# Layer 1 of a two-layer trunk: the latents' FFN spread over all of the first group's attention, their norm in the second group's

## The chip, the cores and the metric

One Trainium2 chip, all 8 of its cores; each runs the same program on its own part of the batch and nothing is exchanged. The metric is the device time in microseconds of the slowest core, given as the median of several executions. Engines are named as in the profile: PE is TensorE, DVE is VectorE, ACT is ScalarE, POOL is GpSimd and SP is SyncE. PEld is the loading of TensorE's weights.

## The reference

Two layers over 32 context sequences of 256 tokens and two latent sequences of 1024 tokens, width 1024. Layer 0 mixes a convolution module and differential attention; layer 1, the one that matters here, has 16 query heads on 4 key heads of 64, with a learned sink logit, over the whole sequence for context tokens and over a band of 128 tokens each side plus a cached context for latents. Each layer ends with a SwiGLU FFN of 2816 hidden units.

```python
def trunk_layer(x, cond, layer, common, mix, ctx_kv):
    ...
    h = rms_norm(x, norm_g[0]) * (1 + sc1) + sh1
    ...
        mixed, kv = mixer_window_gqa(h, mix, ctx_kv)
    x = x + g1 * rms_norm(mixed, norm_g[1])
    h = rms_norm(x, norm_g[2]) * (1 + sc2) + sh2
    gate, up = jnp.split(h @ w_gu, 2, axis=-1)
    f = (jax.nn.silu(gate) * up) @ w_down
    x = x + g2 * rms_norm(f, norm_g[3])
```

In `mixer_window_gqa` the projection `h @ w_qkv` gives q, k and v, latents' q and k get an axial RoPE, and the result of the attention goes through `w_out`.

## The kernel before

**Tiles.** A core holds 1536 columns (tokens) with the features on the partitions, in three groups: groups 0 and 1 are 512 context tokens each, two whole sequences; group 2 is a window of 512 latent tokens, of which the middle 256 are the core's own. x is kept in fp32 (`xT`), the normalized input in bf16 (`hT`), and sub-layer results in `M`. Weights pass through a ring of 12288 columns in SBUF, filled by POOL's queue in the order of `PIECES`; each piece waits until those that lie where it goes have been used. The program of each engine is written out by hand, in one function for each engine, and all waits are semaphore waits on events by name.

**Generators.** To interleave parts of the work, each engine's function describes a part as a Python generator, one `yield` a unit, and `pull(part, n)` takes n units of it. The same pulls stand in the programs of PE, ACT and DVE. An engine executes its instructions strictly in this order, so where a unit is pulled decides what it stands before and behind. The parts that the change touches:

- `attn1(g)`: the attention of group g = 0, 1 in 32 steps, one head of one sequence each. Step i puts the scores of head i + 2 on PE (L823, two matmuls) and their exponential on ACT (L1009), then, after the `yield` in which other parts are pulled, on odd steps a turn (L431: multiplication by the identity, to bring finished heads back to features on partitions) and then the products with the values (L839, four matmuls). On DVE each odd step has `pair_in` (L1531, a copy of the turned heads to `hT`) and `heads_out` (L1521, L1523, L1527: sink added, reciprocal, product). These four DVE instructions are called a set of heads below.
- `fs = ffn_window()`: the latents' FFN of layer 0, 60 units, of which 30 are left here: a gate or an up chunk each (L399, eight matmuls of 512 columns) for the second half of the hidden units, 22 units, then eight down chunks (L504, eleven matmuls). A gate has a silu on ACT (L1114), an up a product on DVE (L1596), a down an addition on DVE (L1604) and a square on ACT. A last pull after the 30 puts down the three sums of squares that are left.
- `norms(post, pre, g, W, pool)`: a sandwich norm in 22 units. Unit 0 takes the root of the sub-layer's sum of squares (ACT L976, L980); units 1 to 8 add a chunk to x (`added`: DVE L1429, L1431); units 2 to 9 square it (ACT L969) and units 4 to 11 sum the squares with a matmul by ones (PE L394); unit 12 takes the second root; units 13 to 20 scale (`scaled`: DVE L1421) and 14 to 21 shift to bf16 (ACT L987). `ns` is the latents' norm between the layers, `na` and `nb` those of groups 0 and 1 after the mixer of layer 1.
- `ps = proj1(2, ...)`: the latents' QKV projection, 14 units: eight query chunks of 256 columns, two key chunks of 512 (both L399, eight matmuls) and four value tiles (L405). A query or key chunk i also needs a RoPE: ACT copies it to bf16 (L1003), PE swaps its rows by a permutation (L422, `swap`), DVE multiplies the chunk by the cosine (L1537), the swapped chunk by the sine (L1541) and adds both (L1543). The swap of a chunk stands one unit later, behind the matmuls of the next chunk, and so does DVE's part.
- `out_a`, `out_b`, `out_s = mixed_out(1, g, ...)`: the output projection of each group, eight units of eight matmuls (L467), whose result ACT copies out (L991) and squares (L969).
- `attn_s1()`: the latents' attention, 16 steps, scores (L867), three exponentials, two masks on DVE (L1832) and products with the values (L882).

**Banks.** PSUM has eight banks of 512 fp32 columns. A part names the banks that it rotates over, and the first matmul of a new use waits until whoever read the old content last has signalled. For a projected chunk that is the cosine product on DVE, for a swapped one the sine product. The latents' projection rotates over banks 5, 6 and 7, group 0's and 1's output projections have bank 5 alone, and norms sum in bank 6.

**Order around the change.** Group 0's attention: units of `fs` in steps 0 to 21, then ten units of `ns`. Group 1's attention: in steps 0 to 11 the other twelve of `ns` and all of `out_a`, then from step 12 on one unit of `na` and thirteen of `ps`, two steps of three. The latents' attention has `out_b`, two units of `na` a step and, from step 11 on, one of `nb`. On SP the rope tables of layer 1 are loaded, and on POOL the mask, the cached keys and values and the second load of the output weights, after the last addition of `ns`.

## Time and profile before

| | us |
|---|---|
| three runs | 1344.14, 1343.25, 1509.29 |
| median | 1344.14 |
| the profiled execution | 1345.47 |
| span of its slowest core | 1343.9 |
| spans of its eight cores | 1329.1 to 1343.9 |

The profiled execution's own time is 1.6 us more than the span from the first to the last instruction of its slowest core, core 5, on which all rows are read. Its time lies 1.33 us over the median. The profile gives each instruction a start and a duration; durations of neighbours on DVE and ACT overlap a little, so what one costs is best read from one start to the next. The clock is the share of TensorE's full clock of 2.4 GHz that was granted; 0.5 is 1.2 GHz.

### The profile page before, as it was taken

The numbers are of one execution on the slowest core, as the hardware profiler recorded it, in microseconds if no ns is written. First come the engines' busy times: TensorE is split into PE (matmuls) and PEld (weight loads), VectorE is DVE, ScalarE is ACT, GpSimd is POOL, SyncE is SP. The second block draws the span as 40 slices with busy tenths as digits, with TensorE's granted clock in tenths as the row PEclk, the third lists the DMA queues.
The fourth block names the chain that finished last, engine by engine and source line by source line (L and its number), as shares of the span: only waits on it lengthen the run. The fifth ranks groups of instructions, "written<-read, shape, count | busy, mean of one in ns | idle before, by whom it ended". The sixth has DMA issues, their size and how long they took to land.

```text
span 1343.9 us, 21430 instructions; the slowest of 8 cores (1329.1 to 1343.9 us)
## 1 busy us (share of the span) xinstructions
PE 1175.4 (87%) x7570; PEld 586.7 (44%) x7570; DVE 526.1 (39%) x1088; ACT 623.9 (46%) x1181; POOL 93.5 (7%) x178
## 2 busy tenths in 40 slices
PE   1589867898788999999899999968888799999995
PEld 0234433344444444444344454424445365555543
DVE  1223645752753252012257013356675421012248
ACT  2345566646777643211246459446595512221132
POOL 1000001000000101000111011001000010000000
PEclk9979988999889999999899999969888999999998
DMA  9838968354657544450477677626303054324313
GB/s 176 163 92 173 206 115 145 63 96 82 118 103 140 94 69 68 76 94 11 76 123 123 113 139 130 108 50 109 64 2 63 1 100 71 58 50 73 65 35 133
DMA packets 38008, 126.66 MB, mean 94 GB/s; under 512 B 7696, under 2 KB 10896, under 8 KB 31376
## 3 DMA queue, kind: packets, MB, share of 16 engines
q0 software_dynamic: 27104, 103.43, 46.1%
q1 hardware_dynamic: 10800, 21.85, 4.8%
q8 instruction: 64, 1.05, 0.3%
q14 instruction: 40, 0.33, 0.1%
HBM read 217.16 MB, written 11.53 MB: 170 GB/s over the span
## 4 chain that ended last, share of the span: by engine, by line
PE 72%; DMA 9%; DVE 9%; ACT 6%; issue 5%; DVEq 0%; ACTq 0%; SPq 0%; POOLq 0%
PE ps L399 38%; PE ps L504 14%; PE ps L467 5%; PE ps L405 3%; PE ps L394 2%; DVE s_tdve L1429 2%; DMA s_ring<-modw 2%; PE ps L706 2%; DMA s_m<-xt 2%; DMA s_x<-xp 1%; DVE s_x L1431 1%; PE ps L823 1%; DVE s_tdve L1421 1%; DMA v<-s_m 1%; PE ps L603 1%
## 5 line engine op out<-in xcount | busy, mean ns | idle before, releaser
L399 PE MATMUL ps<-s_h,s_ring 128*128 128x512 bf16 (+1 forms) x2736 | 572.8, 368 | 21.5 <-DMA s_ring<-w_in 9.8
L399 PEld LDWEIGHTS ps<-s_h,s_ring 128*128 128x128 bf16 x2736 | 267.5, 99 | 309.8 <-issue 46.7
L1596 DVE TENSOR_TENSOR s_r<-s_tact,ps 128x512 bf16<-128x512 f32 (+1 forms) x114 | 72.4, 636 | 364.9 <-PE ps L399 336.0
L504 PE MATMUL ps<-s_r,s_ring 128*128 128x512 bf16 (+1 forms) x912 | 188.2, 362 | 4.8 <-DMA s_ring<-w_down 4.1
L1114 ACT ACTIVATE s_tact<-ps 128x512 f32<-128x512 f32 (+1 forms) x132 | 73.8, 560 | 227.4 <-PE ps L399 227.2
L991 ACT ACTIVATE s_m<-ps 128x512 f32<-128x512 f32 (+2 forms) x128 | 70.4, 551 | 142.0 <-PE ps L504 74.4
L504 PEld LDWEIGHTS ps<-s_r,s_ring 128*128 128x128 bf16 x912 | 89.3, 98 | 95.9 <-issue 10.2
L394 PE MATMUL ps<-s_sqr,s_ones 128*128 128x512 bf16 (+1 forms) x200 | 71.0, 393 | 36.3 <-ACT s_sqr L969 35.0
L969 ACT ACTIVATE s_sqr<-s_m 128x512 bf16<-128x512 f32 (+1 forms) x104 | 60.4, 593 | 85.8 <-DVE s_m L1604 65.8
L467 PE MATMUL ps<-s_h,s_ring 128*128 128x512 bf16 (+1 forms) x384 | 86.2, 372 | 2.0 <-ACT s_m L991 1.1
L969 ACT ACTIVATE s_sqr<-s_x 128x512 bf16<-128x512 f32 (+1 forms) x96 | 56.7, 608 | 58.4 <-DVE s_x L1431 39.0
L1429 DVE SCALAR_TENSOR_TENSOR s_tdve<-s_m,s_mpar,s_rstd 128x512 f32<-128x512 f32 (+1 forms) x96 | 67.3, 701 | 35.2 <-ACT s_rstd L980 35.0
L1009 ACT ACTIVATE s_m<-ps 128x512 bf16<-128x512 f32 x112 | 62.8, 597 | 25.2 <-PE ps L693 15.5
L1009 ACT ACTIVATE s_r<-ps 128x512 bf16<-128x512 f32 (+1 forms) x112 | 58.7, 565 | 23.2 <-PE ps L823 21.6
L1421 DVE SCALAR_TENSOR_TENSOR s_tdve<-s_x,s_mpar,s_rstd 128x512 f32<-128x512 f32 (+1 forms) x88 | 60.3, 721 | 20.5 <-ACT s_h L987 14.3
L1943 POOL DMA_DIRECT2D s_ring<-w_gu x66 | 34.9, 530 | 473.7 <-PE ps L399 198.1
L1431 DVE TENSOR_TENSOR s_x<-s_x,s_tdve 128x512 f32<-128x512 f32 (+1 forms) x96 | 62.2, 647 | 10.0
L987 ACT ACTIVATE s_h<-s_tdve,s_mpar 128x512 bf16<-128x512 f32 (+1 forms) x88 | 60.2, 700 | 9.5 <-DVE s_tdve L1421 9.2
L467 PEld LDWEIGHTS ps<-s_h,s_ring 128*128 128x128 bf16 x384 | 37.4, 101 | 43.2 <-issue 8.4
L1604 DVE TENSOR_TENSOR s_m<-s_m,ps 128x512 f32<-128x512 f32 (+1 forms) x48 | 30.7, 642 | 64.2 <-PE ps L504 62.0
L414 PE MATMUL ps<-s_sc,s_ring 128*128 128x2 bf16 x768 | 22.9, 164 | 33.9 <-ACT s_sc L1145 14.6
L394 PEld LDWEIGHTS ps<-s_sqr,s_ones 128*128 128x128 bf16 x200 | 19.4, 99 | 67.3 <-issue 53.1
(129 smaller groups left out, 1052.1 us busy)
## 6 DMA issues: line engine op xcount, KB each, us to landing
s_ring<-w_gu POOLq DMA_DIRECT2D x66, 512.0 KB, 6.5
s_ring<-modw POOLq DMA_DIRECT2D x24, 1024.0 KB, 10.6
s_ring<-w_down POOLq DMA_DIRECT2D x48, 352.0 KB, 5.4
s_ring<-w_in POOLq DMA_DIRECT2D x10, 1024.0 KB, 9.9
s_ring<-w_out POOLq DMA_DIRECT2D x8, 1024.0 KB, 9.3
s_x<-xp SPq DMA_DIRECT2D x2, 2048.0 KB, 22.2
s_ring<-w_q POOLq DMA_DIRECT2D x4, 1024.0 KB, 10.2
yT<-s_x SPq DMA_DIRECT2D x16, 256.0 KB, 2.0
```

Source lines behind the costliest of these rows:

```text
L394: e.matmul(bk[:, 0:W], ones_t[:, :], SQ[(key, "sq", c)][:, 0:W], start=c == 0, stop=c == 7).then_inc(*PE_DONE.mark(*ev))
L399: m = e.matmul(out, wv[:, k, c0:c0 + 128], h[:, k, s0:s0 + W], start=k == 0, stop=k == 7)
L467: m = e.matmul(bk[:, 0:W], wv[:, k, (c % 4) * 128:(c % 4 + 1) * 128], hT[:, g, k, 0:W], start=k == 0, stop=k == 7)
L504: m = e.matmul(bk[:, 0:W], wv[:, j, :], hid(l, j, g, W), start=j == 0, stop=j == JH - 1)
L969: e.activation(out=buf[:, 0:W], in_=src, func=AF.Square, bias=0.0, scale=1.0).then_inc(*ACT_DONE.mark((key, "sq", c)))
L991: e.activation(out=out, in_=src, func=AF.Copy, bias=0.0, scale=1.0).then_inc(*ACT_DONE.mark(*marks, ("free", ev)))
L1009: e.activation(out=p[:, 0:W], in_=PS[key][:, 0:W], func=AF.Exp, bias=0.0, scale=0.125).then_inc(*ACT_DONE.mark(pkey, ("free", key)))
L1114: e.activation(out=t[:, 0:W], in_=PS[key][:, 0:W], func=AF.Silu, bias=0.0, scale=1.0).then_inc(*ACT_DONE.mark(key + ("silu",), ("free", key)))
L1421: e.scalar_tensor_tensor(t[:, 0:W], x, par(l, n, c, g), RS[(key, "rstd")][:, 0:W], ALU.mult, ALU.mult).then_inc(*DVE_DONE.mark((key, "t", ...
L1429: e.scalar_tensor_tensor(t[:, 0:W], M[:, g, c, 0:W], par(l, 2 if kind == "m" else 5, c, g), RS[(key, "rstd")][:, 0:W], ALU.mult, ALU.mult) ...
L1431: e.tensor_tensor(xT[:, g, c, x0:x0 + W], xT[:, g, c, x0:x0 + W], t[:, 0:W], ALU.add).then_inc(*DVE_DONE.mark(("x", key, c), ("free", (key ...
L1596: e.tensor_tensor(hid(l, j, g, W), TA[ks][:, 0:W], PS[ku][:, 0:W], ALU.mult).then_inc(*DVE_DONE.mark(("hid", l, g, j), ("free", ku), ("fre ...
```

## The change

The pulls in the loops over `attn1(0)`, `attn1(1)` and `attn_s1()` are rewritten, in the same way for PE, ACT and DVE; nothing else is. Group 0's attention gets one unit of `fs` in each of its 32 steps and none of `ns`. Group 1's gets all 22 units of `ns`, three in two steps, in steps 0 to 14, with `out_a`; then, in steps 15 to 31, nine units of `na`, one every other step, and all fourteen of `ps`, in every step but 19, 24 and 29. The latents' attention gets one unit of `na` a step instead of two. The projection `ps` has banks 5 and 7 instead of 5, 6 and 7; `na` now sums in bank 6 beside it. PE's part:

```diff
-        pa, pb, ps = proj1(0, (0, 1, 2, 3, 4, 5)), proj1(1, (0, 1, 2, 3, 4, 5)), proj1(2, (5, 6, 7))
+        pa, pb, ps = proj1(0, (0, 1, 2, 3, 4, 5)), proj1(1, (0, 1, 2, 3, 4, 5)), proj1(2, (5, 7))
...
         for i, _ in enumerate(attn1(0)):
-            if i < 22:
-                pull(fs, 1 if i % 3 else 2)
-            else:
-                pull(fs, 1 if i == 22 else 0)
-                pull(ns, 1)
+            pull(fs, 1)
...
         for i, _ in enumerate(attn1(1)):
-            if i < 12:
-                pull(ns, 1)
+            if i < 15:
+                pull(ns, 1 if i % 2 else 2)
                 pull(out_a, 1)
             else:
-                pull(na, 1 if i == 12 else 0)
-                pull(ps, 1 if i % 3 else 0)
+                pull(na, 1 if i % 2 else 0)
+                pull(ps, 0 if i % 5 == 4 else 1)
...
         for i, _ in enumerate(attn_s1()):
             pull(out_b, 1)
-            pull(na, 2)
+            pull(na, 1)
             pull(nb, 1 if i >= 11 else 0)
```

ACT's and DVE's parts read the same; on DVE the setting of ones and the wait for the rope tables, which stood at step 12, stand at step 15. The engines' order at three places, as it is built. In the rows shown the lines of the changed kernel are lower by 8 on DVE (L1421 there is `added`, L1413 `scaled`); on PE they are the same.

PE at the beginning of group 0's attention, before (L399 are gate and up chunks, L823 scores, L839 products with the values; the number behind ps is the bank):

```order
L399 MATMUL ps5<-s_h,s_ring 128x512 x8
L399 MATMUL ps6<-s_h,s_ring 128x512 x8
L839 MATMUL ps2<-s_r1 128x65 x4
L823 MATMUL ps1<-s_r1 128x256 x2
L399 MATMUL ps7<-s_h,s_ring 128x512 x8
L839 MATMUL ps2<-s_r1 128x65 x4
L823 MATMUL ps0<-s_r1 128x256 x2
L399 MATMUL ps5<-s_h,s_ring 128x512 x8
L839 MATMUL ps3<-s_r1 128x65 x4
L823 MATMUL ps1<-s_r1 128x256 x2
L399 MATMUL ps6<-s_h,s_ring 128x512 x8
L399 MATMUL ps7<-s_h,s_ring 128x512 x8
```

The same place in the changed kernel:

```order
L399 MATMUL ps5<-s_h,s_ring 128x512 x8
L839 MATMUL ps2<-s_r1 128x65 x4
L823 MATMUL ps1<-s_r1 128x256 x2
L399 MATMUL ps6<-s_h,s_ring 128x512 x8
L839 MATMUL ps2<-s_r1 128x65 x4
L823 MATMUL ps0<-s_r1 128x256 x2
L399 MATMUL ps7<-s_h,s_ring 128x512 x8
L839 MATMUL ps3<-s_r1 128x65 x4
L823 MATMUL ps1<-s_r1 128x256 x2
L399 MATMUL ps5<-s_h,s_ring 128x512 x8
```

Two chunks stood together in every third step; now one stands in each.

PE in the middle of the latents' projection, before (L399 a query chunk, L422 the swap of the chunk before it):

```order
L823 MATMUL ps1<-s_r1 128x256 x2
L399 MATMUL ps5<-s_h,s_ring 128x256 x8
L422 MATMUL ps6<-s_m,s_permb 128x256
L431 MATMUL ps4<-s_identb,s_ob 128x128 x2
L839 MATMUL ps2<-s_r1 128x65 x4
L823 MATMUL ps0<-s_r1 128x256 x2
L839 MATMUL ps3<-s_r1 128x65 x4
L823 MATMUL ps1<-s_r1 128x256 x2
L399 MATMUL ps7<-s_h,s_ring 128x256 x8
L422 MATMUL ps5<-s_r1,s_permb 128x256
```

The same place in the changed kernel:

```order
L399 MATMUL ps7<-s_h,s_ring 128x256 x8
L422 MATMUL ps5<-s_r1,s_permb 128x256
L839 MATMUL ps2<-s_r1 128x65 x4
L823 MATMUL ps1<-s_r1 128x256 x2
L399 MATMUL ps7<-s_h,s_ring 128x256 x8
L422 MATMUL ps5<-s_m,s_permb 128x256
L431 MATMUL ps4<-s_identb,s_ob 128x128 x2
L839 MATMUL ps2<-s_r1 128x65 x4
L823 MATMUL ps0<-s_r1 128x256 x2
L399 MATMUL ps7<-s_h,s_ring 128x256 x8
L422 MATMUL ps5<-s_r1,s_permb 128x256
```

Before, a swap goes to the bank that its own chunk held and the next chunk to another; now every query chunk goes to bank 7 and every swap to bank 5.

DVE at the same place, before (L1537, L1541 and L1543 are a RoPE, L1531 to L1527 a set of heads):

```order
L1531 CAST s_h<-ps4 128x256
L1521 TENSOR_TENSOR s_den<-ps3,s_sinkt 128x4
L1523 RECIPROCAL s_den<-s_den 128x4
L1527 TENSOR_TENSOR s_ob<-ps3,s_den 128x2x2x64
L1537 TENSOR_TENSOR s_tdve<-ps7,s_m 128x256
L1541 TENSOR_TENSOR s_tdve<-ps7,s_m 128x256
L1543 TENSOR_TENSOR s_m<-s_tdve 128x256
L1531 CAST s_h<-ps4 128x256
L1521 TENSOR_TENSOR s_den<-ps2,s_sinkt 128x4
L1523 RECIPROCAL s_den<-s_den 128x4
```

And in the changed kernel (L1529, L1533 and L1535 are the RoPE, L1421 and L1423 an addition of `na`):

```order
L1529 TENSOR_TENSOR s_tdve<-ps7,s_m 128x256
L1533 TENSOR_TENSOR s_tdve<-ps5,s_m 128x256
L1535 TENSOR_TENSOR s_m<-s_tdve 128x256
L1421 SCALAR_TENSOR_TENSOR s_tdve<-s_m,s_mpar1,s_rstd 128x512
L1423 TENSOR_TENSOR s_x<-s_x,s_tdve 128x512
L1529 TENSOR_TENSOR s_tdve<-ps7,s_m 128x256
L1533 TENSOR_TENSOR s_tdve<-ps5,s_m 128x256
L1535 TENSOR_TENSOR s_m<-s_tdve 128x256
L1523 CAST s_h<-ps4 128x256
L1513 TENSOR_TENSOR s_den<-ps2,s_sinkt 128x4
L1515 RECIPROCAL s_den<-s_den 128x4
L1519 TENSOR_TENSOR s_ob<-ps2,s_den 128x2x2x64
```

A residual addition of group 0 now stands ahead of every other RoPE.

## Rows read from the trace of the kernel before

**Rows 1.** The page, part 1: busy us, share of the span, instructions

```profile
PE 1175.4 (87%) x7570; PEld 586.7 (44%) x7570; DVE 526.1 (39%) x1088; ACT 623.9 (46%) x1181; POOL 93.5 (7%) x178
```

**Rows 2.** Windows A to E: length, busy PE, PEld, DVE, ACT, POOL, clock, DMA

```profile
796.50:869.60 73.10, 71.64 (x426) 33.75 (x425) 22.74 (x59) 52.76 (x65) 8.45 (x16) 1.00 0.74 130
869.60:894.15 24.55, 12.72 (x88) 5.39 (x87) 18.08 (x43) 12.10 (x22) 0.53 (x1) 0.64 0.46 101
894.15:922.59 28.44, 25.57 (x161) 11.79 (x159) 10.99 (x30) 20.46 (x38) 4.30 (x7) 0.95 0.37 63
922.59:961.95 39.36, 30.55 (x256) 19.11 (x255) 24.68 (x74) 16.79 (x34) 1.61 (x3) 0.91 0.53 87
961.95:1014.40 52.45, 41.66 (x353) 23.29 (x353) 39.78 (x95) 42.79 (x88) 0.53 (x1) 0.82 0.07 12
```

**Rows 3.** Timeline of VectorE in stretch B: start, us, instruction

```profile
875.89 0.74 DVE L1429 SCALAR_TENSOR_TENSOR s_tdve<-s_m,s_mpar,s_rstd 128x512 f32<-128x512 f32 x1
876.74 0.69 DVE L1431 TENSOR_TENSOR s_x<-s_x,s_tdve 128x512 f32<-128x512 f32 x1
877.34 0.75 DVE L1429 SCALAR_TENSOR_TENSOR s_tdve<-s_m,s_mpar,s_rstd 128x512 f32<-128x512 f32 x1
...
878.80 0.41 DVE L1531 CAST s_h<-ps 128x256 bf16<-128x256 f32 x1
...
880.02 0.74 DVE L1429 SCALAR_TENSOR_TENSOR s_tdve<-s_m,s_mpar,s_rstd 128x512 f32<-128x512 f32 x1
```

**Rows 4.** Timeline of TensorE: three in stretch A, two in C

```profile
801.55 0.28 PE L839 MATMUL ps<-s_r 128*128 128x65 bf16 x4
...
802.09 1.90 PE L399 MATMUL ps<-s_h,s_ring 128*128 128x512 bf16 x8
803.83 0.28 PE L839 MATMUL ps<-s_r 128*128 128x65 bf16 x4
...
903.77 1.89 PE L467 MATMUL ps<-s_h,s_ring 128*128 128x512 bf16 x8 [0.18 <-ACT s_m L991]
...
906.50 1.89 PE L467 MATMUL ps<-s_h,s_ring 128*128 128x512 bf16 x8 [0.18 <-ACT s_m L991]
```

**Rows 5.** Timeline of VectorE in stretch D

```profile
936.15 0.41 DVE L1537 TENSOR_TENSOR s_tdve<-ps,s_m 128x256 f32<-128x256 f32 x1
937.20 0.42 DVE L1541 TENSOR_TENSOR s_tdve<-ps,s_m 128x256 f32<-128x256 f32 x1 [0.63 <-PE ps L422]
...
938.07 0.42 DVE L1531 CAST s_h<-ps 128x256 bf16<-128x256 f32 x1
...
939.28 0.41 DVE L1537 TENSOR_TENSOR s_tdve<-ps,s_m 128x256 f32<-128x256 f32 x1
```

**Rows 6.** Timeline of TensorE in stretch D

```profile
922.59 1.05 PE L399 MATMUL ps<-s_h,s_ring 128*128 128x256 bf16 x8
923.47 0.28 PE L431 MATMUL ps<-s_identb,s_ob 128*128 128x128 bf16 x2
...
936.82 0.27 PE L422 MATMUL ps<-s_m,s_permb 128*128 128x256 bf16 x1 [1.33 <-DVE s_tdve L1537]
```

**Rows 7.** Groups of ScalarE, 796.5 to 870: busy us, mean ns, idle

```profile
L1009 ACT ACT_TABLE_LOAD x11 | 14.1, 1283 | 2.0 <-PE ps L823 1.9
```

**Rows 8.** Timeline of VectorE in stretch E, two scalings

```profile
996.89 1.41 DVE L1421 SCALAR_TENSOR_TENSOR s_tdve<-s_x,s_mpar,s_rstd 128x512 f32<-128x512 f32 x2
```

**Rows 9.** Timeline of TensorE in stretch E, two successive steps

```profile
985.20 1.90 PE L467 MATMUL ps<-s_h,s_ring 128*128 128x512 bf16 x8
...
988.20 1.90 PE L467 MATMUL ps<-s_h,s_ring 128*128 128x512 bf16 x8
```

**Rows 10.** Windows, same columns as rows 2, around the fall of the clock

```profile
871.30:878.30 7.00, 3.59 (x37) 1.92 (x37) 4.57 (x10) 4.09 (x8) 0.00 (x0) 0.88 1.05 220
878.30:892.00 13.70, 6.91 (x43) 3.00 (x43) 11.72 (x29) 5.57 (x10) 0.00 (x0) 0.50 0.13 27
```

**Rows 11.** Timeline of POOL's queue, one weight piece

```profile
867.14 0.53 POOL L1943 DMA_DIRECT2D s_ring<-w_out  x1 [9.00 <-PE ps L394]
```

More of the change, by code:

```diff
@@ L1350, in act_program @@
         for i, _ in enumerate(attn1(0)):
-            if i < 22:
-                pull(fs, 1 if i % 3 else 2)
-            else:
-                pull(fs, 1 if i == 22 else 0)
-                pull(ns, 1)
+            pull(fs, 1)
         na = norms(("m", 1, 0), ("b", 1, 0), 0, 512)
@@ L1358, in act_program @@
         for i, _ in enumerate(attn1(1)):
-            if i < 12:
-                pull(ns, 1)
+            if i < 15:
+                pull(ns, 1 if i % 2 else 2)
                 pull(out_a, 1)
             else:
-                pull(na, 1 if i == 12 else 0)
-                pull(ps, 1 if i % 3 else 0)
+                pull(na, 1 if i % 2 else 0)
+                pull(ps, 0 if i % 5 == 4 else 1)
         ns = norms(("m", 1, 2), ("b", 1, 2), 2, 256)
@@ L1368, in act_program @@
             pull(out_b, 1)
-            pull(na, 2)
+            pull(na, 1)
             pull(nb, 1 if i >= 11 else 0)
@@ L1856, in dve_program @@
         for i, _ in enumerate(attn1(0)):
-            if i < 22:
-                pull(fs, 1 if i % 3 else 2)
-            else:
-                pull(fs, 1 if i == 22 else 0)
-                pull(ns, 1)
+            pull(fs, 1)
         na = norms(("m", 1, 0), ("b", 1, 0), 0, 512)
@@ L1864, in dve_program @@
         for i, _ in enumerate(attn1(1)):
-            if i < 12:
-                pull(ns, 1)
+            if i < 15:
+                pull(ns, 1 if i % 2 else 2)
                 pull(out_a, 1)
             else:
-                if i == 12:
+                if i == 15:
                     e.memset(v1[2][:, :, :, 64:66], 1.0).then_inc(*DVE_DONE.mark(("vones1", 2)))
                     w.wait_ge(*ready(("rope", 1)))
-                pull(na, 1 if i == 12 else 0)
-                pull(ps, 1 if i % 3 else 0)
+                pull(na, 1 if i % 2 else 0)
+                pull(ps, 0 if i % 5 == 4 else 1)
         ns = norms(("m", 1, 2), ("b", 1, 2), 2, 256)
@@ L1877, in dve_program @@
             pull(out_b, 1)
-            pull(na, 2)
+            pull(na, 1)
             pull(nb, 1 if i >= 11 else 0)
```

## The prediction, made before the changed kernel was run

> **What bounds the kernel now.** I first read the page's busy times: TensorE is busy 1175.4 us, 87% of the span [rows 1], so the question is where its idle time lies. The cores are within 15 us of each other, so the profiled one stands for all. I cut the part that the change touches at TensorE's own instructions [rows 2]. A is steps 0 to 21 of group 0's attention with all thirty remaining units of the latents' FFN: 73.10 us, PE busy 71.64. B is steps 22 to 31, with the first half of the latents' norm beside them: 24.55 us, PE busy 12.72, clock 0.64. C is steps 0 to 11 of group 1's attention with the rest of that norm and group 0's output projection: 28.44 us. D is its last steps with the latents' QKV projection: 39.36 us, PE busy 30.55. E is the latents' attention: 52.45 us, PE busy 41.66, clock 0.82. Together 217.90 us with 35.8 us in which TensorE does nothing. B is bound by VectorE: its timeline [rows 3] runs without a gap, two residual adds (1.45 us each, from 875.89 to 877.34, a scaling and an addition) and one set of heads (1.22 us, 878.80 to 880.02), so that two steps take 4.1 us, while a bare step costs TensorE only 0.54 us (801.55 to 802.09 [rows 4]). D is a chain through VectorE as well [rows 5]: the cosine product at 936.15, TensorE's swap at 936.82 [rows 6], the sine product at 937.20, its sum, the heads at 938.07, the next cosine at 939.28. A rope of 256 columns is thus 1.92 us and the heads 1.21.
>
> **Stretches A and B after the change.** The thirty FFN units are one to a step over all 32 steps. No matmul is added or removed. The ten steps of B now stand between units, at 0.54 us each, and every second one has a turn of two short matmuls, some 0.1 us: 73.10 + 10 x 0.54 + 5 x 0.1 = 79.0 us. Then follows what no unit covers: the last three sums of squares, the last heads on VectorE (1.22), their turn, the first scores and exponentials of group 1. I take 3.5 us, an estimate between 1.8 (heads and one bare step) and 5.3 (three times that wait and three bare steps). ScalarE stays just under: it loads a table 11 times for the exponential, 1.28 us each [rows 7], and as often for the silu, in two steps two loads, two exponentials and a silu, about 4.4 us against TensorE's 2 x 2.28 + 0.1 = 4.7 (801.55 to 803.83 [rows 4] is one step with a unit). That cover is thin, but the ratio was the same before. So A and B: 82.5 instead of 97.65, a gain of 15.1 us. It can't be more than 17 (the two bounds of the 3.5) and I see no less than 11, if the thin cover tears at every other unit.
>
> **Stretch C.** It now has 15 steps, 22 norm steps instead of 12, and the same eight projection chunks. A step with a chunk takes 2.73 us today (903.77 to 906.50 [rows 4]); eight are 21.8. The norm's eight sums come in between, 0.22 each, 1.8. VectorE has three adds (4.35) and one set of heads (1.21) in two steps, 5.6 us, as much as TensorE's two steps, and ScalarE must square an added row before it copies the projection's chunk out of the single bank that the projection has; for that coupling I add 0.9. That is 24.5. The seven steps left have no matmuls but 0.54 us each; they last as long as VectorE and ScalarE take: eight scalings of 0.70 (two take 1.41 [rows 8]) are 5.6, three sets of heads 3.6, the two roots and their latencies 1.3: 10.5. C is 35.0 instead of 28.44, which gives back 6.6 us (bounds 3 and 10).
>
> **Stretch D.** Here I put most of the answer. It has 17 steps of attention instead of 20 and gets a load like that which B lost: nine steps of group 0's norm, eight adds among them, all on the engine that already sets the pace. And the projection may only use banks 5 and 7, since bank 6 holds the norm's sum. In the instruction order each query chunk from the third on goes to bank 7 and each swap to bank 5. So a chunk's matmuls wait until the cosine product of the chunk before has left bank 7, and the swap stands behind them on TensorE: between cosine and sine lie now also eight matmuls, 0.88 us (922.59 to 923.47 [rows 6]), or 1.74 for a key chunk, as eight matmuls of 512 columns take in A (802.09 to 803.83 [rows 4]). What is queued behind the waiting matmul are the swap, the turn, the product with the values and the next scores, and VectorE waits for the swap. VectorE's chain is: nine sets of heads, 9 x 1.21 = 10.9; eight adds, 8 x 1.45 = 11.6; the first rope 1.92 (its successor goes to a free bank); six at 1.92 + 0.88 = 2.80, 16.8; the eighth 1.92 + 1.74 = 3.66; the key ropes have 512 columns, three operations of 0.69 [rows 3] instead of 0.42 [rows 5], so 1.92 + 3 x 0.27 = 2.7, and the first of them waits 1.74 more, 4.4; the second 2.7; start and end 1.5. Sum 53.5 us, against 39.36 today: 14.1 given back. Without the bank effect it is 53.5 - 6 x 0.88 - 2 x 1.74 = 44.7, or 5.4 given back.
>
> A rule of the Trainium skill speaks against this part: in Perfetto Trace Analysis, section Optimizing Tensor Performance, independent groups of matmuls should rotate through different PSUM banks, so that the emptying of one overlaps the matmuls of the next. By the rule the two-bank pool gives the 53.5 that I sum; if it did not matter the 44.7 would stand. Today's rows have three banks and show a matmul of the swap, not one of the projection, behind the cosine [rows 6].
>
> **Stretch E.** It loses eight adds of group 0 (they are in D now) and one of its two norm steps a step. Its first eight steps are bound by TensorE at 3.00 us (985.20 to 988.20 [rows 9]) once nothing else is late: 24.0 plus 1.8 for the start, instead of 28.7. Of the last eight, four have scalings of group 0 and masks (2.3 us each, an estimate from two masks 0.65, half of the heads 0.6, a scaling 0.70 and the wait for the exponentials), and four the adds of group 1's norm as today, 2.8 each (1.45 + 0.65 + 0.6): 20.4. E is 46.2 instead of 52.45, a gain of 6.3 us (bounds 2 and 11; ScalarE's 42.79 busy us less seven squares of 0.52 leave 39.2 as the floor).
>
> **Clock.** The sum so far is -15.1 + 6.6 + 14.1 - 6.3 = -0.7 us, at the clock of the rows used. In D TensorE would be busy about 3.4 of each 8.2 us. In today's trace a stretch with 3.59 busy us in 7.00 ended with the fall to half, and 6.91 busy us in the 13.70 after it did not bring it back [rows 10], while today's D, 30.55 in 39.36, kept 0.91 [rows 2]. So I expect D to be at half for a good part. Each waited-for group of matmuls then costs its time once more: 6 x 0.88 + 2 x 1.74 + half of each swap, 10 x 0.14, + about 1.4 in the first projection chunk of E = 11.6 us if all of D is at half. I take a third, 4 us. Prediction for the profiled execution: its span of 1343.9 and 1.6 around it, together 1345.47, - 0.7 + 4 = 1348.8; the median of the runs shown is 1344.14, 1.3 lower, so 1347.5 us. That is no change: 2% is 27 us, about what a measurement of this kernel can tell from no change.
>
> **Transfers.** POOL's order is the same. Group 0's second half of the output weights was issued at 867.14, when the down piece in its place had been used [rows 11]. The last down units move to steps 26 to 29, some 14 us ahead of the chunk that needs the last of these weights; landing takes about 10. I put it at zero. POOL's wait for the latents' last add now ends in step 5 of group 1, 15 us later in the order, but the weights behind it wait for bigger things, the use of the query weights. If the cover failed it would be one landing, 10 us once.
>
> **Rivals.** (1) The bank wait hides behind other work, because VectorE is late anyway: D is 44.7, and of the clock's 4 only 1 is left, the time 1347.5 - 8.8 - 3 = 1335.7. For it: TensorE idles ahead of its swaps already, 1.33 us at 936.82 [rows 6], so it has room. Against it: VectorE does nothing between cosine and sine in any of those rows, so nothing can hide there. (2) The norms moved into C and D cost nothing, since their steps had room on VectorE (24.68 busy in 39.36): D stays at 39.36 and C's and E's terms stand, 1344.1 - 15.1 + 6.6 - 6.3 = 1329.3. Against it is the chain of rows 5, in which that room lies between cosine and sine. (3) The slower side: the clock falls at the start of D and stays down through its whole length; 1344.1 - 0.7 + 11.6 = 1355.0, slower than before by 0.8%. It decides for slower as soon as more than 0.7 us is lost to the half clock. For it are the two stretches at 0.50 in rows 10. Against it is that matmuls at half speed fill the time better. (4) A weight lands late: 1347.5 + 10 = 1357.5. (5) The change doesn't do what it says: its order is plain on every engine, so I give it nothing.
>
> **How the numbers follow.** Forecast (between 1341 and 1351) 0.52, rival 1 0.18, rival 2 0.08, rival 3 0.17, rival 4 0.05. The range reaches from rival 1 to rival 4: 1333 to 1358, a little beyond the first for the terms' own errors, the bounds of C and E included. None of the cases reaches 27 us, so within 2% gets 0.94, and 0.03 each side for what I don't see.
>
> **What would show it.** In the changed profile: (a) no stretch at half clock in group 0's attention, and its 32 steps in about 80 us; (b) VectorE nearly gapless in steps 0 to 5 of group 1; (c) in D, projection matmuls (line 399) waiting on the cosine product and a gap of about 1.5 us between the cosine and the sine product, the whole stretch near 54 us and longer at half clock; (d) E near 46 us; (e) all up to 796.5 us and all after E unchanged, 329.5 us for the last part. It is wrong if D stays under 46 us, if E stays over 50, or if the time falls below 1333.

## The result, and the profile after

The changed kernel takes 1364.36 us, median of four runs (1357.69 to 1374.67), against 1343.70 for the kernel before (four runs). The ratio is 1.0133 with a 95% interval of 1.0101 to 1.0166. It is slower by 1.3%, less than the 2% that a measurement tells from no change by the bound used above, but its interval leaves no doubt about the sign. The forecast was 1347.5, the range 1333 to 1358, so the time lies beyond its upper end. Medians are of all executions, while those in which one die ran at a lower clock are left out of every ratio; e6_banks_only had only two others, of 1351.24 and 1350.49 us, too few for a ratio.

The profiled execution took 1361.98 us, with a span of 1360.3 on its slowest core, core 6; the eight spans are 1342.1 to 1360.3. On the page TensorE is about as busy as before [rows 1], though the records of 122 of its matmuls are missing from this trace; so the 16.4 us of additional span are mostly idle time, or work at another clock:

```profile
PE 1177.6 (87%) x7448; PEld 593.8 (44%) x7570; DVE 527.0 (39%) x1088; ACT 623.1 (46%) x1181; POOL 94.0 (7%) x178
```

Windows of the changed kernel, with the columns of [rows 2]: first A and B together, C, D and E, then pieces around the fall and the return of the clock, as in [rows 10].

```profile
795.97:879.16 83.19, 77.74 (x493) 37.60 (x503) 29.72 (x85) 58.24 (x76) 9.02 (x17) 1.00 0.70 128
879.16:915.19 36.03, 28.79 (x179) 13.52 (x181) 22.57 (x49) 26.92 (x51) 4.31 (x7) 0.88 0.62 113
915.19:980.66 65.47, 43.80 (x243) 25.24 (x246) 34.56 (x86) 20.25 (x40) 2.15 (x4) 0.57 0.24 42
980.66:1031.84 51.18, 41.75 (x344) 23.92 (x348) 29.97 (x80) 38.66 (x80) 0.00 (x0) 0.78 0.05 10
...
905.00:910.00 5.00, 3.07 (x33) 1.75 (x33) 3.04 (x8) 3.85 (x7) 2.54 (x4) 0.99 1.00 182
910.00:915.19 5.19, 2.52 (x17) 1.10 (x17) 4.88 (x13) 4.78 (x9) 0.00 (x0) 0.50 0.94 117
...
921.00:922.00 1.00, 0.00 (x0) 0.00 (x0) 0.90 (x3) 0.29 (x1) 0.00 (x0) 1.00 0.03 8
...
930.00:950.00 20.00, 11.35 (x63) 6.95 (x63) 10.53 (x26) 5.67 (x11) 0.50 (x1) 0.50 0.29 52
...
965.00:974.00 9.00, 6.17 (x31) 3.30 (x31) 6.09 (x12) 2.69 (x5) 0.53 (x1) 0.50 0.35 58
974.00:980.66 6.66, 4.62 (x48) 3.41 (x47) 4.97 (x13) 2.79 (x6) 0.53 (x1) 0.95 0.11 11
```

The first row is the gain that was looked for: A and B last 83.19 instead of 97.65, at full clock throughout. C gives back 7.6, D gives back 26.1, and E, which lost half of its norm steps, is only 1.3 shorter. The four sum to 235.9, 18.0 more than before; the rest of the program is 1.6 shorter. The lower rows show the clock: full until 910, then at 1.2 GHz from the light steps at the end of C through nearly all of D. It came back twice: from about 920.1 to 923.5, until just behind TensorE's first wait for a bank (2.49 us), and from about 974.7 to 981.5, over the last 6 us of D and the first of E.

VectorE in D, as in [rows 5] (L1529, L1533 and L1535 are cosine, sine and sum, L1421 and L1423 an addition of `na`):

```profile
933.26 0.41 DVE L1529 TENSOR_TENSOR s_tdve<-ps,s_m 128x256 f32<-128x256 f32 x1
936.01 0.42 DVE L1533 TENSOR_TENSOR s_tdve<-ps,s_m 128x256 f32<-128x256 f32 x1 [2.33 <-PE ps L422]
936.53 0.43 DVE L1535 TENSOR_TENSOR s_m<-s_tdve 128x256 bf16<-128x256 f32 x1
936.88 0.75 DVE L1421 SCALAR_TENSOR_TENSOR s_tdve<-s_m,s_mpar,s_rstd 128x512 f32<-128x512 f32 x1
937.73 0.69 DVE L1423 TENSOR_TENSOR s_x<-s_x,s_tdve 128x512 f32<-128x512 f32 x1
938.34 0.42 DVE L1529 TENSOR_TENSOR s_tdve<-ps,s_m 128x256 f32<-128x256 f32 x1
```

TensorE at the end of C, in D at the same place and at the first key chunk, as in [rows 6], and three projection chunks of E, as in [rows 9]:

```profile
905.09 0.38 PE L394 MATMUL ps<-s_sqr,s_ones 128*128 128x512 bf16 x1 [1.10 <-ACT s_sqr L965]
...
907.27 0.38 PE L823 MATMUL ps<-s_r 64*128 64x256 bf16 x2 [0.48 <-ACT s_r L1005]
908.64 0.27 PE L431 MATMUL ps<-s_identb,s_ob 128*128 128x128 bf16 x2 [0.99 <-DVE s_den L1513]
...
911.76 0.58 PE L823 MATMUL ps<-s_r 64*128 64x256 bf16 x2 [1.96 <-ACT s_r L1005]
...
933.82 1.86 PE L399 MATMUL ps<-s_h,s_ring 128*128 128x256 bf16 x8 [2.37 <-DVE s_tdve L1529]
935.48 0.42 PE L422 MATMUL ps<-s_r,s_permb 128*128 128x256 bf16 x1
...
955.11 3.57 PE L399 MATMUL ps<-s_h,s_ring 128*128 128x512 bf16 x8 [1.83 <-DVE s_tdve L1529]
...
983.12 3.60 PE L467 MATMUL ps<-s_h,s_ring 128*128 128x512 bf16 x8
...
997.95 1.90 PE L467 MATMUL ps<-s_h,s_ring 128*128 128x512 bf16 x8
...
1004.14 1.90 PE L467 MATMUL ps<-s_h,s_ring 128*128 128x512 bf16 x8
```

The last fence also holds four waits at the end of C. Read the two together. The eight matmuls of a query chunk wait for the cosine product of the chunk before; they begin at 933.82, 0.15 after it ends. Their next start, the swap's, is 1.66 later (0.88 in [rows 6]), and only then can the sine product follow. VectorE stands still for 2.33 us, where it was 0.63. So the mechanism is the one that the prediction described, at half speed. The group of the sine products over all of D adds it up:

```profile
L1533 DVE TENSOR_TENSOR s_tdve<-ps,s_m 128x256 f32<-128x256 f32 (+1 forms) x10 | 4.8, 479 | 24.0 <-PE ps L422 19.7 <-PE ps L399 4.3
```

24.0 us of VectorE's idle time lie ahead of these ten instructions. The same group before has 5.2.

### The profile page after: what moved, and what is told of

Its sections match the earlier page's. It is cut to its first block, busy times and chain, and to the rows that moved or that the text cites. A ratio compares the mean times of both kernels' runs of the same rounds, so it can differ in the third digit from the quotient of the medians.

```text
span 1360.3 us, 21289 instructions; the slowest of 8 cores (1342.1 to 1360.3 us)
## 1 busy us (share of the span) xinstructions
PE 1177.6 (87%) x7448; PEld 593.8 (44%) x7570; DVE 527.0 (39%) x1088; ACT 623.1 (46%) x1181; POOL 94.0 (7%) x178
## 3 DMA queue, kind: packets, MB, share of 16 engines
q8 instruction: 64, 1.05, 0.3%
## 4 chain that ended last, share of the span: by engine, by line
PE 72%; DMA 9%; DVE 8%; ACT 5%; issue 5%; DVEq 0%; ACTq 0%; SPq 0%; POOLq 0%
PE ps L399 39%; PE ps L504 14%; PE ps L467 5%; PE ps L405 3%; PE ps L394 2%; DMA s_ring<-modw 2%; DVE s_tdve L1421 2%; PE ps L706 2%; DMA s_m<-xt 2%; DMA s_x<-xp 1%; PE ps L823 1%; DVE s_x L1423 1%; DVE s_tdve L1413 1%; PE ps L603 1%; DMA v<-s_m 1%
## 5 line engine op out<-in xcount | busy, mean ns | idle before, releaser
L399 PE MATMUL ps<-s_h,s_ring 128*128 128x512 bf16 (+1 forms) x2680 | 580.0, 373 | 40.3 <-DVE s_tdve L1529 17.6
L399 PEld LDWEIGHTS ps<-s_h,s_ring 128*128 128x128 bf16 x2736 | 270.3, 100 | 331.2 <-issue 69.0
L394 PE MATMUL ps<-s_sqr,s_ones 128*128 128x512 bf16 (+1 forms) x184 | 65.0, 386 | 34.6 <-ACT s_sqr L965 33.5
L467 PE MATMUL ps<-s_h,s_ring 128*128 128x512 bf16 (+1 forms) x376 | 86.3, 377 | 3.2 <-ACT s_m L987 1.6
L1421 DVE SCALAR_TENSOR_TENSOR s_tdve<-s_m,s_mpar,s_rstd 128x512 f32<-128x512 f32 (+1 forms) x96 | 67.3, 701 | 36.2 <-ACT s_rstd L976 36.0
L1005 ACT ACTIVATE s_r<-ps 128x512 bf16<-128x512 f32 (+1 forms) x112 | 58.4, 567 | 28.1 <-PE ps L823 23.9
L1413 DVE SCALAR_TENSOR_TENSOR s_tdve<-s_x,s_mpar,s_rstd 128x512 f32<-128x512 f32 (+1 forms) x88 | 60.6, 722 | 18.0 <-ACT s_h L983 11.8
L1423 DVE TENSOR_TENSOR s_x<-s_x,s_tdve 128x512 f32<-128x512 f32 (+1 forms) x96 | 62.2, 648 | 10.0
```

The lines of the kernel that those rows point to most:

```text
L394: e.matmul(bk[:, 0:W], ones_t[:, :], SQ[(key, "sq", c)][:, 0:W], start=c == 0, stop=c == 7).then_inc(*PE_DONE.mark(*ev))
L399: m = e.matmul(out, wv[:, k, c0:c0 + 128], h[:, k, s0:s0 + W], start=k == 0, stop=k == 7)
L467: m = e.matmul(bk[:, 0:W], wv[:, k, (c % 4) * 128:(c % 4 + 1) * 128], hT[:, g, k, 0:W], start=k == 0, stop=k == 7)
L1005: e.activation(out=p[:, 0:W], in_=PS[key][:, 0:W], func=AF.Exp, bias=0.0, scale=0.125).then_inc(*ACT_DONE.mark(pkey, ("free", key)))
L1413: e.scalar_tensor_tensor(t[:, 0:W], x, par(l, n, c, g), RS[(key, "rstd")][:, 0:W], ALU.mult, ALU.mult).then_inc(*DVE_DONE.mark((key, "t", ...
L1421: e.scalar_tensor_tensor(t[:, 0:W], M[:, g, c, 0:W], par(l, 2 if kind == "m" else 5, c, g), RS[(key, "rstd")][:, 0:W], ALU.mult, ALU.mult) ...
```

## The experiments

All stretches below are cut at the same instructions of each kernel (first scores of group 0, first chunk of group 0's output projection, first query chunk of the latents, first scores of the latents, last turn before the latents' output projection). "Idle" is that of VectorE ahead of the ten sine products in D. Lengths in us. Each row is read on the slowest core of one profiled execution.

| kernel | A+B | C | D | clock in D | idle | E | ratio to before |
|---|---|---|---|---|---|---|---|
| before | 97.60 | 28.44 | 39.36 | 0.91 | 5.2 | 52.44 | 1 |
| changed | 83.19 | 36.03 | 65.47 | 0.57 | 24.0 | 51.18 | 1.0133 |
| e1_own_bank | 83.20 | 35.71 | 49.09 | 0.80 | 7.7 | 51.18 | 1.0010 |
| e2_norm_back | 83.36 | 35.82 | 37.41 | 0.85 | 7.3 | 53.61 | 0.9934 |
| e3_old_two_banks | 97.61 | 28.38 | 51.39 | 0.80 | 19.0 | 52.47 | 1.0095 |
| e4_filled | 83.46 | 36.43 | 56.28 | 0.91 | 14.6 | 51.33 | 1.0055 |
| e5_out_spread | 83.19 | 34.94 | 35.77 | 0.95 | 5.2 | 53.57 | 0.9913 |
| e6_banks_only | 83.37 | 35.83 | 51.26 | 0.69 | 21.5 | 54.53 | none |
| e7_spread_both | 83.20 | 34.17 | 34.25 | 1.00 | 5.2 | 55.54 | 0.9925 |
| e8_last_tile | 83.20 | 35.01 | 35.78 | 0.95 | 5.2 | 52.24 | 0.9906 |
| e9_after_last_tile | 83.73 | 36.08 | 66.02 | 0.66 | 23.7 | 51.45 | 1.0134 |

The cores of one execution differ in D and E. The same cuts on all eight cores of each of these executions, median and range:

| kernel | D | E |
|---|---|---|
| before | 39.4 (38.05 to 40.86) | 52.4 (52.44 to 52.47) |
| changed | 63.4 (62.74 to 65.71) | 51.2 (48.47 to 51.19) |
| e1_own_bank | 48.8 (47.72 to 49.30) | 51.1 (50.71 to 51.28) |
| e2_norm_back | 37.4 (35.51 to 38.06) | 53.6 (52.21 to 53.85) |
| e3_old_two_banks | 52.0 (51.34 to 57.20) | 52.4 (52.44 to 52.47) |
| e4_filled | 55.8 (55.01 to 56.36) | 50.8 (49.78 to 51.33) |
| e5_out_spread | 35.0 (34.22 to 35.79) | 54.4 (53.57 to 54.54) |
| e6_banks_only | 51.6 (51.26 to 55.29) | 54.5 (53.64 to 54.56) |
| e7_spread_both | 34.2 (34.21 to 35.80) | 54.9 (52.85 to 55.73) |
| e8_last_tile | 35.5 (34.21 to 35.81) | 52.2 (52.22 to 52.26) |
| e9_after_last_tile | 63.9 (62.83 to 66.02) | 51.0 (50.85 to 51.45) |

The large differences in D stand on every core. One of a microsecond or two, in D or in E, needs more than one core before it can be put down to an edit.

The first four tell the wait for a bank, the moved norm and the clock apart.

**e1_own_bank.** The changed kernel, but a swap goes into the bank that its own chunk held, which its cosine product has just left, and the chunks alternate between 5 and 7. No instruction is added or taken away, and each matmul stands where it stood:

```diff
-                    swap(("q", 1, 2, i - 1), 256, XB1, pool)
+                    swap(("q", 1, 2, i - 1), 256, XB1, (PS.place[("q", 1, 2, i - 1)],))
```

(and the same in the other two calls, for the last query chunk and the key chunks)

> The changed kernel with one difference: a swap goes into the bank that its own chunk held, chunks alternate between banks 5 and 7, so that no chunk waits for the cosine product of the chunk just before it. If the bank wait (with the half clock that follows from it) is what made stretch D 65.5 us, D is 44.7 to 50 us, the gap between cosine and sine falls from 2.3 us to about 0.6, and the kernel takes 1341 to 1346 us, a ratio to the kernel before of 0.998 to 1.002. If instead the eight additions of group 0's norm on VectorE are the cause, D stays over 58 us and the ratio over 1.007.

It took 1346.82 us, ratio 1.0010 (0.9999 to 1.0021). Nearly the whole loss is gone, by the choice of the swaps' bank alone. VectorE in D, two rows of its timeline:

```profile
934.05 0.42 DVE L1529 TENSOR_TENSOR s_tdve<-ps,s_m 128x256 f32<-128x256 f32 x1
935.20 0.42 DVE L1533 TENSOR_TENSOR s_tdve<-ps,s_m 128x256 f32<-128x256 f32 x1 [0.73 <-PE ps L422]
```

Windows D and E of it:

```profile
915.38:964.47 49.09, 35.10 (x246) 20.86 (x245) 34.51 (x86) 20.11 (x40) 2.14 (x4) 0.80 0.31 55
964.47:1015.65 51.18, 42.69 (x349) 23.91 (x347) 29.95 (x80) 38.66 (x80) 0.00 (x0) 0.78 0.05 11
```

The wait is 0.73 instead of 2.33. D is 16.4 shorter, and VectorE's idle time ahead of the sine products 16.3 less (24.0 - 7.7): the one is the other. The half clock that went with the wait is part of it, as the clock in D is 0.80 instead of 0.57. E doesn't move, so E's length isn't a matter of the banks.

**e2_norm_back.** The changed kernel with `na` put back where it was, one unit ahead and two a step in E, and the projection on three banks again; the spread FFN and the moved latents' norm stay.

```diff
-proj1(2, (5, 7))
+proj1(2, (5, 6, 7))
...
-                pull(na, 1 if i % 2 else 0)
+                pull(na, 1 if i == 15 else 0)
...
-            pull(na, 1)
+            pull(na, 2)
```

> The changed kernel with group 0's norm put back where it was (one step at the start of stretch D, two a step in E) and three banks for the projection: the change in A, B and C alone. A and B keep the 14.5 us, C costs its 7.6, D has no additions and 17 steps, nine sets of heads 10.9 and ropes 21 us and 1.5: 34 to 38 us, E is 51 to 53. Sum 1332 to 1337 us, ratio about 0.993. If the spreading of the FFN itself costs something later (transfers, the clock), the ratio is 1.000 or more.

It took 1337.92 us, ratio 0.9934 (0.9917 to 0.9950), faster than before. Windows D and E:

```profile
916.40:953.81 37.41, 31.00 (x240) 19.43 (x240) 23.59 (x70) 16.59 (x33) 2.14 (x4) 0.85 0.41 72
953.81:1007.42 53.61, 41.86 (x347) 23.59 (x352) 40.12 (x96) 42.48 (x87) 0.00 (x0) 0.80 0.05 11
```

Between e1 and e2 D differs by 11.7 us: eight additions at 1.45 are 11.6. They cost D their full duration, though VectorE is busy 34.5 of 49.1 us there. In E the same additions are worth 2.4 (53.61 - 51.18). Moving them was a loss of some 9 us (1346.82 against 1337.92) even without the bank wait.

**e3_old_two_banks.** The kernel before with nothing changed but the banks of the projection, `proj1(2, (5, 7))`.

> The kernel before, with only the projection's three banks cut to 5 and 7: the bank effect alone, with no added norm step beside it. If each chunk's matmuls then stand between cosine and sine, stretch D grows from 39.4 by 8.8 us at full clock and by up to 20 if the clock falls to half: 48 to 60 us, ratio 1.006 to 1.014. If the wait hides behind other work, D grows by less than 2 us and the ratio is 1.000 to 1.002.

It took 1360.60 us, ratio 1.0095 (1.0072 to 1.0118). D of it, and the group of the sine products:

```profile
920.74:972.13 51.39, 34.35 (x255) 21.32 (x255) 24.84 (x74) 16.84 (x34) 1.62 (x3) 0.80 0.40 67
```

```profile
L1541 DVE TENSOR_TENSOR s_tdve<-ps,s_m 128x256 f32<-128x256 f32 (+1 forms) x10 | 4.8, 479 | 19.0 <-PE ps L422 15.4 <-PE ps L431 3.6
```

A bank taken from an otherwise untouched kernel costs 12.0 us in D on this core, with 13.8 more of idle time ahead of the sine products, of which a little was there in other places before. On cores 1, 2 and 5 D is longer still, 54.92 to 57.20, at a clock of 0.64 to 0.66. All other stretches are within 0.1 of the kernel before.

**e4_filled.** The changed kernel with 56 matmuls more: seven of 128x512 ahead of each of the eight waiting chunks, into bank 6, in the time in which TensorE would wait anyway. From the eighth unit on they are added to the running sum of group 0's norm and change its values, so this is a probe of the time and no version to keep.

```diff
+        def fill(unit):
+            w.wait_ge(*freed((("a", 1, 2), "sum")))
+            for n in range(7):
+                e.matmul(banks[6][:, :], ones_t[:, :], hT[:, 2, n, :], start=unit < 7, stop=unit < 7)
...
+                if g == 2 and i >= 2:
+                    fill(i)
```

> The changed kernel with seven matmuls more of 512 columns before each waiting chunk of the latents' projection, 56 in all, written into bank 6 (from the eighth unit on they are added into the running sum of group 0's norm, which changes that norm's values). They stand where TensorE waits 1.8 to 2.4 us anyway, and take 1.5 us at full clock. If the half clock is what lengthened D from 53.5 to 65.5 us, the work added keeps the clock up and D falls to 54 to 58 us, the ratio to 1.003 to 1.008. If the clock has no part in it, D is 65 us or longer and the ratio 1.013 or more.

It took 1354.58 us, ratio 1.0055 (1.0035 to 1.0074): more work than the changed kernel, and some 0.8% less time. Its windows (the start of D, which still has the half clock from C; then two pieces of D), and TensorE and VectorE in it (L793 the added matmuls; the program's later lines are higher by 9):

```profile
918.00:922.40 4.40, 4.22 (x26) 2.48 (x25) 2.19 (x10) 3.87 (x9) 0.00 (x0) 0.63 0.00 0
922.40:945.00 22.60, 18.03 (x132) 10.16 (x133) 13.66 (x35) 7.06 (x15) 0.54 (x1) 1.00 0.26 47
945.00:963.50 18.50, 12.51 (x78) 5.89 (x77) 11.22 (x25) 5.74 (x11) 1.07 (x2) 0.97 0.43 77
```

```profile
931.77 1.68 PE L793 MATMUL ps<-s_h,s_ones 128*128 128x512 bf16 x7
934.95 1.03 PE L399 MATMUL ps<-s_h,s_ring 128*128 128x256 bf16 x8 [1.49 <-DVE s_tdve L1538]
935.82 0.27 PE L422 MATMUL ps<-s_r,s_permb 128*128 128x256 bf16 x1
```

```profile
936.20 0.42 DVE L1542 TENSOR_TENSOR s_tdve<-ps,s_m 128x256 f32<-128x256 f32 x1 [1.40 <-PE ps L422]
```

At full clock the wait is 1.40 instead of 2.33, and D 56.28 instead of 65.47. So about 9.2 us of D are the half clock on the slowest cores (7.6 between the medians of the eight cores), and 56.3 is what the same order takes nearly without it; the prediction's sum for full clock was 53.5. The clock still fell in two places of this D, from its start to about 921.3 and from about 962.2 to 969, so the 9.2 are rather too low than too high.

Three more kernels came after these, to complete the square of banks and norm and to look for a better order.

**e6_banks_only.** e2's order, but with banks 5 and 7 alone: the spread, no additions in D, the two banks.

> The changed kernel with group 0's norm put back into stretch E, but the projection still on banks 5 and 7: the two-bank wait without the eight additions, the fourth corner beside the changed kernel (both, D 65.5 us), e1_own_bank (additions alone, 49.1) and e2_norm_back (neither, 37.4). If the two costs simply add at a given clock, D is 33.5 + 8.8 = 42.3 us by VectorE's chain at full clock and 48 to 54 us with the clock at half, ratio 1.002 to 1.007. If the bank wait costs only together with the additions, D is below 41 us and the ratio 0.997 or less.

Its window D, and the group of the sine products:

```profile
915.09:966.35 51.26, 37.18 (x241) 22.55 (x241) 23.66 (x70) 16.64 (x33) 2.14 (x4) 0.69 0.28 53
```

```profile
L1533 DVE TENSOR_TENSOR s_tdve<-ps,s_m 128x256 f32<-128x256 f32 (+1 forms) x10 | 4.8, 478 | 21.5 <-PE ps L422 20.1 <-PE ps L431 1.4
```

D now stands in four versions with the FFN spread: 37.4 with neither, 49.1 with the additions (+11.7), 51.3 with two banks (+13.9), 65.5 with both. The two sum to 25.6 and together cost 28.1; the 2.5 between them would fit the clock, 0.69 with the banks alone and 0.57 with both, but by the medians of the eight cores the sum is 25.6 and both together cost 26.1, so the two costs simply add within what the cores differ by. The bank wait lowers the clock in D without the additions (0.69); neither wait nor additions leaves it at 0.85, the additions alone at 0.80.

**e5_out_spread.** e2, with the eight chunks of group 0's output projection one every other step instead of one in each of eight steps. It asks whether C is bound by VectorE, in which case C falls to 30 to 33 us, or by the order of ScalarE's work and waits across engines, and whether light steps at its end bring the half clock.

```diff
             if i < 15:
                 pull(ns, 1 if i % 2 else 2)
-                pull(out_a, 1)
+                pull(out_a, 0 if i % 2 else 1)
             else:
+                pull(out_a, 1 if i == 15 else 0)
```

> The kernel e2_norm_back (the change in A, B and C alone, three banks) with group 0's output projection in every other step of stretch C instead of in its first eight, so that TensorE's work lies beside all of VectorE's. C took 35.8 us there, of which the last seven steps had hardly a matmul. If VectorE's work (8 additions 11.6, 8 scalings 5.3, heads 8.5, with gaps some 28) bounds C throughout, C falls to 30 to 33 us and the kernel to 1330 to 1334 us, ratio 0.988 to 0.992. If C is bound by the order of ScalarE's work or by waits across engines, it stays at 35 us and the ratio at 0.993.

It took 1331.69 us, ratio 0.9913 (0.9899 to 0.9926), the fastest of all. Its windows C, D and E:

```profile
874.62:909.56 34.94, 30.06 (x181) 13.64 (x181) 22.82 (x51) 28.03 (x53) 2.54 (x5) 0.90 0.31 66
909.56:945.33 35.77, 27.85 (x241) 17.80 (x240) 22.95 (x67) 15.26 (x31) 3.90 (x7) 0.95 0.72 118
945.33:998.90 53.57, 43.11 (x354) 23.57 (x352) 40.11 (x96) 42.50 (x87) 0.00 (x0) 0.80 0.05 11
```

Against e2, C is 0.9 shorter and D 1.6, at clock 0.95 instead of 0.85, and the idle time ahead of the sine products is 5.2 again, as before the change. At the start of D the clock is now full: the first query chunk takes 1.03 instead of 1.89. The ratio came out as foretold, but C did not fall to 30 to 33, so VectorE does not set its pace throughout. VectorE is done with its part of C at 905.6 and then stands:

```profile
910.82 0.42 DVE L1525 CAST s_h<-ps 128x256 bf16<-128x256 f32 x1 [5.16 <-PE ps L431]
```

ScalarE has no gap from 896.5 to 909.7 in the same trace, with copies and squares of the spread chunks among its other work, and the last chunks begin 3.7 and 3.8 us apart. That is the other answer on record, ScalarE's order and waits across engines.

**e7_spread_both.** e5, with three units of `na` in two steps of E instead of two in each, to see whether E suffers from too many norm steps.

```diff
-            pull(na, 2)
+            pull(na, 1 if i % 2 else 2)
```

> e5_out_spread with group 0's norm at three steps in two instead of two a step in stretch E. E took 53.6 us in e2_norm_back with VectorE and TensorE taking turns at being late. If the crowding of additions in its first eight steps is what lengthened it, E falls to 50 to 52 us and the ratio is 0.002 below that of e5_out_spread. If E is bound by TensorE's and ScalarE's own work, E stays within 0.7 us and the ratio does too.

It took 1334.14 us, ratio 0.9925 (0.9907 to 0.9942), not told apart from e5. D and E:

```profile
909.19:943.44 34.25, 26.30 (x242) 17.03 (x240) 23.00 (x67) 15.23 (x31) 3.89 (x7) 1.00 0.74 122
943.44:998.98 55.54, 44.34 (x354) 24.12 (x353) 40.36 (x96) 42.40 (x87) 0.00 (x0) 0.75 0.05 10
```

E did not get shorter; in this execution it was 2.0 longer, at clock 0.75 instead of 0.80, and D 1.5 shorter. On the eight cores E is 52.85 to 55.73 here and 53.57 to 54.54 in e5, and D 34.2 to 35.8 in both, so the two differences lie within those between cores. The theory that E suffers from crowded norm steps got no support.

Reading the traces at E's start turned up another cause for its length. In the kernel before, the first output chunk of E (at 964.20) takes 1.90; in the changed kernel, at 983.12, it takes 3.60, and over 2.5 on the slowest core of every version so far with the changed pulls, e4 among them, in which the clock had been full through most of D. It isn't so on every core: on cores 1 and 2 of the changed kernel the clock stayed full there, the first chunk took 1.90 and E 48.47 us, where it took 51.17 to 51.19 on cores 0 and 3 to 6. The slow start of E is thus worth 2.7 us. Before, the last value tile of the latents' projection stood between the two attentions (at 960.98); now it is in step 31, ahead of two waits of about 1 us each. Two more kernels put it back.

**e8_last_tile.** e5 with this in all three engines' programs:

```diff
-                pull(ps, 0 if i % 5 == 4 else 1)
+                pull(ps, 0 if i % 5 == 4 or i == 31 else 1)
```

> e5_out_spread with the fourteenth unit of the latents' projection (the last value tile, eight matmuls) taken out of step 31 and put between group 1's attention and the latents', where the kernel before has it. In e5 and in every version with the changed pulls the granted clock falls to half some 1 to 1.5 us after stretch E begins, and the first output chunk takes about 3.6 us instead of 1.90; before, with that tile at 960.98 to 961.95, it stays full. Theory: the nearly bare last 3 us of D take the clock away. Then the first chunk of E takes 1.90, E is about 51 instead of 53.6, D at most 1.0 longer; ratio about 0.990 (e5: 0.9913). Rival: the fall comes from what lies further back in D or from E's own start; then the first chunk still takes about 3.6, E stays at 53.6, and D grows by up to 1.0, ratio 0.991 to 0.992.

It took 1331.73 us, ratio 0.9906 (0.9890 to 0.9922). The start of E on TensorE:

```profile
952.60 1.04 PE L405 MATMUL ps<-s_ring,s_h 128*128 128x256 bf16 x8
953.57 0.72 PE L867 MATMUL ps<-s_m 64*128 64x128 bf16 x6
...
956.04 1.67 PE L467 MATMUL ps<-s_h,s_ring 128*128 128x512 bf16 x7 [0.16 <-issue]
...
958.61 1.90 PE L467 MATMUL ps<-s_h,s_ring 128*128 128x512 bf16 x8
```

The first chunk ran at full clock (a record of one matmul is missing), as the theory had it. It did so on all eight cores, and on none in e5. E is 1.3 shorter than in e5 on the slowest core and 2.1 between the medians of the eight, of the 2.6 that were promised; the ratio is not told apart from e5's, as this is too little for it.

**e9_after_last_tile.** The changed kernel with the same edit.

> The changed kernel with the same edit and nothing else: the last value tile between the two attentions. If the second fall of the clock (at about 981.8) is what makes the first output chunk slow, E goes from 51.2 to about 48.5 and D from 65.5 to at most 66.5; ratio about 1.012 instead of 1.0133. If E's missing gain has nothing to do with it, E stays at 51.2 and the ratio at 1.013 or above.

It took 1363.71 us, ratio 1.0134 (1.0116 to 1.0152): nothing. TensorE at the start of E:

```profile
975.38 0.27 PE L431 MATMUL ps<-s_identb,s_ob 128*128 128x128 bf16 x2 [2.03 <-DVE s_den L1513]
976.59 0.37 PE L431 MATMUL ps<-s_identb,s_ob 128*128 128x128 bf16 x2 [0.94 <-DVE s_h L1523]
976.75 1.91 PE L405 MATMUL ps<-s_ring,s_h 128*128 128x256 bf16 x8
...
981.21 3.60 PE L467 MATMUL ps<-s_h,s_ring 128*128 128x512 bf16 x8
```

On this core, and on core 7, the clock had fallen before the tile came (1.91 for its eight matmuls, which take 1.04 at full clock), behind a wait of 2.03 rather than 1.05 us for VectorE. But on the other six cores the tile ran at full clock, in 1.03, right ahead of E, and the clock fell at the start of E all the same. So the tile's work in time is not enough to hold the clock; what else decides it stays open. With the additions in D this edit repairs nothing.

## Why the prediction was wrong, by its own steps

- **A and B: right.** 83.2 against 82.5, at full clock and so by point (a).
- **C: right.** 36.0 against 35.0. Point (b) held only in part: VectorE had pauses of 3.0 us ahead of the first addition, for the root, and of 1.4 and 0.8 for the values' products.
- **D's mechanism: right.** Query chunks wait on the cosine product, the swap stands behind them, VectorE behind the swap. At full clock the gap was foretold at about 1.5 and measured 1.40 (e4). The additions cost what was summed for them (11.7 and 11.6). Rival 1, that the bank wait hides, is out by e3, and rival 2, that the additions cost nothing, by e1 against e2. By the Trainium skill, Perfetto Trace Analysis, section Optimizing Tensor Performance, independent groups of matmuls should rotate through different banks so that the emptying of one lies beside the matmuls of the next. Both pairs of runs agree with it, by 16.4 us of D (changed against e1) and 12.0 (e3 against before), the clock's part included.
- **D's sum at full clock: 2.8 short** (53.5 against the 56.3 of e4, whose first microseconds are still at half clock). Start and end were put at 1.5; in e1 VectorE waits there 1.57, 0.43 and 0.69 for turns and 1.17 instead of 0.63 for its first sine product. In the other direction the bank effect itself, at full clock, is 6.9 (14.6 of e4 less 7.7 of e1) instead of 8.8.
- **The clock: the step that failed.** I had worked out 11.6 us for a D wholly at half clock and taken 4, "a third", on the argument that matmuls at half speed fill the time better. D was at 1.2 GHz nearly from end to end (0.57), and e4 prices that at 9.2 us in D; the first projection step of E, from 983.12 to 988.85, took 5.7 instead of 3.0, 2.7 more. Together 11.9: the price was right and the share wrong. That the price came out so close is in part luck, as its parts missed in opposite directions: 10.2 was worked out for D, where e4 shows 9.2, and 1.4 for the chunk in E, where it was 2.7. The evidence stood in [rows 10]: 6.91 busy us in 13.70 did not bring the clock back. The changed D is 11.35 busy in 20.00, much like it. Rival 3, with 0.17, was the case that happened, but its 1355.0 is still too low, by E and the edges of D. The range did not take the two misses together either: 1355.0 and the 4.3 between E's forecast gain and its lower bound of 2 are 1359.3, over its end of 1358.
- **E: the second miss.** 51.2 instead of 46.2, a gain of 1.3 where the bounds were 2 and 11. The start took 2.5 instead of 1.8; the first step had the 2.7 of the clock; the seven after it took 3.10 each (997.95 to 1004.14 are two) instead of 3.00, 0.7; the last eight took 21.4 instead of 20.4. E is as long in e1 and e4, so the half clock of D isn't its cause: the clock had come back and fell once more at about 981.5, 0.9 us into E, behind the nearly bare end of D. On cores 1 and 2 it did not, and E is 48.47 there. I had priced this chunk as part of the clock of D, but the last value tile, which the new pulls moved out of the place between D and E, stood in no term. e8 shows that with it there the clock holds in e5's order, and e9 that it doesn't in the changed kernel; what makes the clock fall there stays open, and only its price is shown. The remaining 2.4 are mis-sized steps, which I did not test.
- **Nothing late: right.** The stretches around are 1.6 us shorter in sum and no chunk waited for a weight.

The account from the forecast of the profiled execution (1348.8) to its time (1361.98): A and B 0.7, C 1.0, D 12.0, E 5.0, less the 4 already taken for the clock and 1.6 elsewhere, is 13.1 of 13.2.

## What to carry to other kernels

When a pool of banks shrinks, write out which instruction then stands between a producer and its consumer on the in-order engine: here eight matmuls came between cosine and sine, and letting the dependent matmul reuse its own chunk's bank took them out at no cost. An addition moved to a stretch in which its engine is idle 37% of the time [rows 2] is free only if that idle time isn't part of a chain through the same engine; here it cost its whole duration. And where a stretch of the profile at hand shows the half clock for a like mix of work and pauses, price the changed stretch at half clock from end to end as a case of its own, and give it a good part of the chance. Read a difference of one or two microseconds on all cores before giving it a cause.
